# Suffix sums of stick-breaking attention: full-precision products replaced by split one-pass products

### Which function is being tuned?

```python
z = jnp.einsum('bqhd,bkhd->bhqk', qb, kk) * scale
log_beta = jax.nn.log_sigmoid(z)
log_one_minus = jnp.where(mask, jax.nn.log_sigmoid(-z), 0.0)
suffix = lax.cumsum(log_one_minus, axis=3, reverse=True) - log_one_minus
A = jnp.where(mask, jnp.exp(log_beta + suffix), 0.0)
outs.append(jnp.einsum('bhqk,bkhd->bqhd', A, vv))
```

### What was edited?

The masked values `sp` are split: ScalarE copies each head to `sp_high` (one-pass type), GpSimd subtracts it from `sp` in place. Both triangles of ones are copied to one-pass buffers by GpSimd at the start of its work in each layer. For each head TensorE then does four one-pass products instead of three full ones; the two with the triangle cover the 384 columns of a head in one instruction. ScalarE's copies stand behind its high part 18; GpSimd's subtractions stand behind the masks and ahead of the `rstd` of the retention heads.

```diff
+        sp_high = sp_rest[:, 0:HS * TRI].rearrange("p (a n) -> p a n", n=TRI)
...
-                pe.wait_ge(sp_masked.sem, sp_masked.at(l, h + 1))
+                pe.wait_ge(sp_masked.sem, sp_masked.at(l, 2 + HS + h + 1))
                 acc = claim(("c", h), l)
-                nc.tensor.matmul(acc[:, 0:SEQ], suffix[:], sp[:, h, 0:SEQ], start=True, stop=False)
-                nc.tensor.matmul(acc[:, P:SEQ], ones[:], sp[:, h, SEQ:TRI], start=False, stop=True)
-                nc.tensor.matmul(acc[:, SEQ:TRI], suffix[:], sp[:, h, SEQ:TRI], start=True,
+                for part in (sp_high, sp):
+                    nc.tensor.matmul(acc[:, 0:TRI], split(suffix_moves), split(part[:, h, :]), start=(part is sp_high),
+                                     stop=False)
+                nc.tensor.matmul(acc[:, P:SEQ], split(ones_moves), split(sp_high[:, h, SEQ:TRI]), start=False,
+                                 stop=False)
+                nc.tensor.matmul(acc[:, P:SEQ], split(ones_moves), split(sp[:, h, SEQ:TRI]), start=False,
                                  stop=True).then_inc(filled[banks[("c", h)]], 1)
...
-                high_parts(16, 19)
+                high_parts(16, 18)
+                for h in range(HS):
+                    act.wait_ge(sp_masked.sem, sp_masked.at(l, 2 + h + 1))
+                    nc.scalar.activation(split(sp_high[:, h, :]), sp[:, h, :], ACT.Copy).then_inc(w_exp.sem, 1)
+                high_parts(19, 19)
...
+                pool.wait_ge(const_in, N_CONST * 16)
+                nc.gpsimd.tensor_copy(split(suffix_moves), suffix[:]).then_inc(sp_masked.sem, 1)
+                nc.gpsimd.tensor_copy(split(ones_moves), ones[:]).then_inc(sp_masked.sem, 1)
                 for h in range(HS):
                     causal(h, sp_done, sp_masked, l)
+                for h in range(HS):
+                    wait_apart(pool, w_exp.sem, w_exp.at(l, h + 1))
+                    nc.gpsimd.tensor_tensor(split(sp[:, h, :]), sp[:, h, :], split(sp_high[:, h, :]),
+                                            ALU.subtract).then_inc(sp_masked.sem, 1)
                 for h in range(HR):
                     wait_apart(pool, head_var.sem, head_var.at(l, h + 1))
```

More of the change, by code:

```diff
@@ L458, in build @@
         sp = carve(HS, TRI)
+        twin_of(sp)
+        twin_of(gr, gs)
+        sp_rest = arena[:, gr.offset:gr.offset + 2 * TT * D]
+        sp_high = sp_rest[:, 0:HS * TRI].rearrange("p (a n) -> p a n", n=TRI)
+        suffix_moves, ones_moves = (sp_rest[:, HS * TRI + i * P:HS * TRI + (i + 1) * P] for i in range(2))
         moments_flat = carve(HR * TT * 6)
@@ L626, in build @@
         sp_done = signal("sp_done", HS)
-        sp_masked = signal("sp_masked", HS)
+        sp_masked = signal("sp_masked", 2 + 2 * HS)
         logw = signal("logw", HS)
-        w_exp = signal("w_exp", HS)
+        w_exp = signal("w_exp", 2 * HS)
         w_masked = signal("w_masked", HS)
@@ L3044, in causal @@
             def causal(h, wait, signal_, l):
-                wait_apart(pool, wait.sem, wait.at(l, h + 1))
+                wait_apart(pool, wait.sem, wait.at(l, h + 1 + (HS if wait is w_exp else 0)))
                 blocks = sp[:, h, :].rearrange("p (a n) -> p a n", n=P)[:, 0:3:2, :]
```

### What did one profiled run look like?

How to read it: one execution, slowest core, us unless ns; L and a number is a source line. 1 busy time by engine, 2 the same in 40 slices (tenths; PEclk the granted TensorE clock), 3 DMA queues, 4 the chain that set the end, 5 groups by cost and what they waited for, 6 DMA issues and landing times. The chain is left out here.

```text
span 1689.6 us, 23664 instructions
## 1 busy us (share of the span) xinstructions
PE 1661.9 (98%) x9485; PEld 1262.9 (75%) x9485; DVE 858.1 (51%) x1418; ACT 652.7 (39%) x920; POOL 172.9 (10%) x242
## 2 busy tenths in 40 slices
PE   9999999999999999999999999999999999999996
PEld 7888889999788887999988876444548887544453
DVE  6566564444746656444457855322126885532223
ACT  5456443433445544433344542111115464211111
POOL 2020001111102000111111130000002131000000
PEclk9999999999999999999999999999999999999999
DMA  8544545553654454555366428999995634999995
GB/s 321 186 134 148 174 155 195 180 193 109 240 179 145 150 175 150 196 178 196 102 222 190 151 90 316 409 424 423 424 386 173 185 101 148 334 425 422 423 423 214
DMA packets 156285, 396.64 MB, mean 235 GB/s; under 512 B 20496, under 2 KB 85008, under 8 KB 135696
## 3 DMA queue, kind: packets, MB, share of 16 engines
q1 hardware_dynamic: 156176, 395.18, 64.3%
HBM read 394.10 MB, written 1.05 MB: 234 GB/s over the span
## 5 line engine op out<-in xcount | busy, mean ns | idle before, releaser
L918 PE MATMUL ps<-split,split 128*128 128x256 f32 (+3 forms) x1872 | 631.3, 337 | 1.2 <-DVE split L911 0.7
L922 PE MATMUL ps<-split,split 128*128 128x256 f32 (+3 forms) x1872 | 627.7, 335 | 0.2
L919 PE MATMUL ps<-split,split 128*128 128x256 f32 (+3 forms) x1872 | 623.5, 333 | 0.0
L896 DVE TENSOR_TENSOR split<-ring,split 128x2048 fp32r<-128x2048 f32 x136 | 312.6, 2305 | 253.9 <-ACT split L889 253.8
L918 PEld LDWEIGHTS ps<-split,split 128*128 128x128 f32 x1872 | 351.5, 188 | 36.7 <-issue 2.1
L922 PEld LDWEIGHTS ps<-split,split 128*128 128x128 f32 x1872 | 351.7, 188 | 35.9 <-DVE split L2293 1.3
L919 PEld LDWEIGHTS ps<-split,split 128*128 128x128 f32 x1872 | 352.9, 188 | 33.0 <-issue 0.5
L889 ACT ACTIVATE split<-ring 128x2048 fp32r<-128x2048 f32 x136 | 260.3, 1915 | 278.0 <-PE ps L922 268.9
L1775 PE MATMUL ps<-ring,arena 128*64 128x512 f32 x512 | 112.8, 592 | 0.0
L2943 DVE SCALAR_TENSOR_TENSOR arena<-arena,ps 128x256 f32<-128x256 f32 x32 | 15.4, 481 | 167.1 <-ACT arena L2218 131.6
L1775 PE MATMUL ps<-arena 128*64 128x512 f32 x256 | 98.8, 592 | 0.0
(11 more groups left out here) (262 smaller groups left out, 1781.9 us busy)
## 6 DMA issues: line engine op xcount, KB each, us to landing
ring<-in_w_in SPq DMA_DIRECT2D x52, 1024.0 KB, 5.1
ring<-in_w_gate_up SPq DMA_DIRECT2D x44, 1024.0 KB, 5.3
ring<-in_expert_w_down SPq DMA_DIRECT2D x32, 1024.0 KB, 11.6
ring<-in_expert_w_gate SPq DMA_DIRECT2D x24, 1024.0 KB, 11.5
ring<-in_expert_w_up SPq DMA_DIRECT2D x24, 1024.0 KB, 13.5
ring<-in_w_down SPq DMA_DIRECT2D x22, 1024.0 KB, 4.9
ring<-in_w_in SPq DMA_DIRECT2D x28, 768.0 KB, 4.6
high<-in_expert_w_down SPq DMA_DIRECT2D x16, 1024.0 KB, 11.5
```

Source lines behind the costliest of these rows:

```text
L896: nc.vector.tensor_tensor(split(slot), slot, split(high[:, n % HIGH, :]), ALU.subtract).then_inc(low_done.sem, 1)
L918: nc.tensor.matmul(acc, sh, mh, start=start, stop=False)
L919: nc.tensor.matmul(acc, *second, start=False, stop=False)
L922: return nc.tensor.matmul(acc, *third, start=False, stop=stop)
```

### How fast was the old version?

| what | before |
| --- | --- |
| median time | 1686.69 us |
| profiled execution, its time and its span | 1691.36 us, 1689.6 us |
| TensorE busy, share of the span | 1661.9 us, 98% |
| VectorE, ScalarE, GpSimd busy | 858.1, 652.7, 172.9 us |
| granted TensorE clock, mean | 0.993 |
| suffix sums, layer 1: first product, then first product of `gr0` | 125.06 us, 132.00 us |
| one-pass products of 512 columns after that, start to start | 0.23 us |
| GpSimd's triangle mask L3048, alone | 0.41 us |
| the same at 100.31 us, beside a VectorE subtract L896 from 100.06 us for 2.29 us | 2.31 us |
| GpSimd's masks of all heads end, ScalarE idle from and until | 105.4 us; 110.95 us, 119.77 us |

### What was expected?

The prediction took TensorE, busy 98% of the span, to bound the kernel. `gr0` starting 4.5 us later, twice, makes 9 us; with 1 to 2 us for a lower clock it forecast 1697 us, range 1691.5 to 1702.5 us.

### Faster or slower?

The kernel now needs 0.63% more time.

The changed kernel took 1699.04 us (median of 4, 1697.57 to 1699.16) against 1687.21 us before on the same chip (median of 4, 1686.3 to 1688.92): ratio 1.0063, 95% interval 1.0051 to 1.0076, or 11.8 us slower. The profiled execution took 1699.16 us with a span of 1697.4 us. TensorE's busy time fell from 1661.9 to 1658.2 us, and GpSimd's rose from 172.9 to 195.8 us. The two profiled spans differ by 7.8 us only. The profiled execution before (1691.36 us) had two spells of a lower clock far behind the changed stretches, with 0.71 granted over 1020 to 1030 us and 0.66 over 1430 to 1440 us; the one after had one (0.83 over 1030 to 1040 us) between layer 2 and the last 20 us.

A forecast was written before the change was run, and what follows sets the result against it.

The forecast's parts named there:

- The way to the other side: GpSimd's subtractions run beside VectorE, much shorter than estimated; deviations not held up, `gr0` 1.2 us a layer earlier: 1684.2 us.
- The bound: Ahead of `gr0`: VectorE must first read the first head's sums, so only about 1.2 us a layer could be had.
- the first figure: Suffix sums on TensorE: some 4 us for eight heads instead of 6.94 us, about 3 us a layer removed.
- The delay: At `gr0`'s bank: VectorE frees it at about 136.5 us, `gr0` starts 4.5 us later; twice, 9 us.
- the 12.2 us forecast: VectorE after the first deviation: 6.0 us statistics and scaling, 1.3 us evictions, 4.4 us low parts, 0.5 us first head.
- The step that was off: GpSimd's subtractions: could start at about 111.4 us, but taken to start at 114.5 us, after VectorE's two low parts.
- The clock: TensorE behind the hole: its clock may drop for a moment, 1 to 2 us added in all.
- the forecast total: Whole kernel: 9 us of delay over two layers plus 1 to 2 us for the lower clock; 1697 us predicted.

### Why was the prediction right?

**The main cause.** The change made the kernel 11.8 us slower, 1699.04 us instead of 1687.21 us, and GpSimd's eight new subtractions a layer are why. They stand ahead of the reciprocal deviations of the retention heads, and their 10.42 us hold up VectorE, which in its own order must scale those heads, evict `rg1` and make two low parts before it reads the first head's sums; only then may the next projection, `gr0`, write that bank. The first product of `gr0` came 10.31 and 9.95 us after the first sum instead of 6.94 us in both layers. With the subtractions left out, and with them the low part of the sums (products with zeros took its place, so that TensorE did as many), it came after 5.9 us, and the kernel took 1685.65 us instead of 1699.04 us, against 1687.8 us for the kernel before in the same set of runs. With the old full-precision products put back and the subtractions kept, the kernel took 1698.98 us: the products have no part in the loss. The way to the other side that the prediction named, subtractions so short that the deviations are not held up, did not come about: the first deviation let VectorE go on at 123.53 us instead of 116.70 us.

**The gain is real but off the path.** The prediction said that about 3 us a layer leave TensorE, and that no more than 1.2 us of them could be had, because VectorE frees `gr0`'s bank only just ahead of the moment at which TensorE used to get there. The bound holds; the first figure was somewhat high. With nothing to wait for, eight heads take about 4.6 us instead of 6.94 us, so that 2.4 us a layer can leave TensorE (a head takes 0.57 us, not 0.5 us as estimated). Without the subtractions 1.05 and 1.03 us a layer were kept, and TensorE waited 1.20 us for VectorE.

**The delay was sized too high.** The prediction put the first subtraction at 114.5 us, behind both of VectorE's low parts, the first deviation at 124.3 us and the delay at 4.5 us a layer. The subtractions began at 111.93 us, and the first deviation let VectorE go at 123.53 us. From there VectorE needed the 12.2 us forecast; in layer 1 0.8 us of the difference is the earlier deviation, and 0.4 us that this whole stretch ran later in the second trace. The delay was 3.37 and 3.01 us. The step that was off is that GpSimd must wait for both of VectorE's low parts. Single instructions of the changed kernel, GpSimd and then VectorE, show what happens:

```profile
111.93 1.56 POOL L3079 TENSOR_TENSOR split<-arena,split 128x384 fp32r<-128x384 f32 x1 [6.16 <-ACT split L2000]
113.46 3.05 POOL L3079 TENSOR_TENSOR split<-arena,split 128x384 fp32r<-128x384 f32 x1
116.47 1.02 POOL L3079 TENSOR_TENSOR split<-arena,split 128x384 fp32r<-128x384 f32 x1
```

```profile
110.35 2.29 DVE L901 TENSOR_TENSOR split<-ring,split 128x2048 fp32r<-128x2048 f32 x1
112.55 3.09 DVE L901 TENSOR_TENSOR split<-ring,split 128x2048 fp32r<-128x2048 f32 x1
```

The first subtraction got in between the two low parts and held up the second one (3.09 us instead of 2.29 us); the second subtraction then waited it out (3.05 us instead of 1.02 us). In these rows the engines take turns by whole instructions. The Trainium skill, "SBUF — State Buffer", section "SBUF: two separate sides", says that VectorE's second port pair is GpSimd's only one and is held for a whole instruction by whichever started first, also by a VectorE instruction with two SBUF inputs, against a GpSimd instruction that reads SBUF; the rows agree, both ways round.

**The clock was sized too low.** The prediction allowed 1 to 2 us in all for a lower clock behind the hole, and nothing measured stood behind that figure; it cost about 4.3 us, since the stretch from `gr0` to the attention output took 24.0 and 25.2 us instead of 22.5 us. Over ten microseconds from about the end of the hole the granted clock was 0.83 in layer 1 and 0.66 in layer 2, and for some 3.6 and 6 us products of 512 columns started up to 0.43 us apart instead of 0.23 us. With 18 products of ones filling the hole, the clock stayed at 1.00, `gr0` started no earlier, and the kernel took 1695.32 us: 3.7 us came back. The Trainium skill, "TensorE: Matmul & The Clock Gate", section "What's actually happening", has two levels, 1.2 and 2.4 GHz; by an estimate from these, 512 columns take 0.43 us at the lower one, and the trace agrees.

**How much was luck.** The direction and the chain of waits were right for the reason given. The nearness of the total was luck: the two errors of size have opposite signs, 9 us and 1 to 2 us forecast, 6.4 us and 4.3 us found, and so the forecast total of 10 to 11 us lay near the measured 11.8 us. About 1 us of it lies outside the stretches measured here and is not explained; the runs of the kernel before differ by more among themselves (1686.3 to 1688.92 us).

**Moving the subtractions is no cure here.** Put behind the deviations on GpSimd, they meet VectorE's next two low parts, and TensorE waits for them instead; the kernel took 1696.55 us. Before the change GpSimd was idle from the end of the masks at 105.4 us on, but after it the copies that it needs came from 111.24 us on; earlier copies weren't tried, so whether they would save the gain is not shown.

### What carries over to other kernels?

Before making products cheaper, look at what the next products wait for: here the next projection needed a bank that another engine freed about 1.2 us before TensorE came, and about 1 us of 2.4 us was had even with nothing delayed. Work that goes to an idle engine stands in that engine's order: what stands behind it there waits until it is done (here the first deviation came 6.8 us later), and an idle share of 90% says nothing about the few microseconds that count. A hole in TensorE can cost more than its length, because the products behind it may run at the lower clock: here, behind holes of 4.1 us, 1.6 and 2.7 us more.

### What did the hardware show that I had not expected?

- Holes of about the same length had different effects. With the full products back, TensorE waited 3.11 us ahead of `gr0` in layer 1 and the products behind it kept their 0.23 us; in layer 2 of the same execution it waited 2.75 us, and a granted clock of 0.83 followed.
- The lower clock also came with no single long hole. With the subtractions moved back TensorE had waits of 1.61 and 2.22 us with one head's sums between them, and the sums behind the second wait already ran slower: the last head took 0.43 us from its first to its second product of 384 columns, instead of 0.18 to 0.23 us in the heads before the waits.
- Within a head, the two one-pass products of 128 columns start 0.06 us apart, and a product of 384 columns takes 0.17 to 0.25 us to the next one's start, while a full-precision product takes 0.43 us to the next one's start for 256 columns and 0.22 us for 128.
